# A wait ahead of four expert weight loads, and expert weights split into 4 KB runs

## What was changed

In layer 0 the queue waits, ahead of piece 4, until the four stores to `token_rows` have landed; piece 4 and all that come after it start behind that. Every piece of the experts, in both layers, moves in runs of at most 4096 bytes: four packets for each partition in place of one of 16 KB. The bytes and where they land are the same.

```
+HELD = 4
...
                     if n < RING + 2 and slot == RING + 1:
                         sp.wait_ge(m.route_p, l + 1)
                         sp.wait_ge(m.rows_t, 2 * TL[l])
+                    if l == 0 and n == HELD:
+                        sp.wait_ge(m.hs_w, 16 * TL[0])
                     if n < RING + 2 and slot == RING and l == 1:
                         sp.wait_ge(o_p, HEADS)
-                    sp.dma_start(slot_tile(slot), expert_srcs(l, e)[k]).then_inc(w_in[slot], 16)
+                    sp.dma_start(slot_tile(slot), expert_srcs(l, e)[k], max_dma_last_dim=4 * D).then_inc(w_in[slot], 16)
```

## The computation

```
def _moe(h, router_w, router_b, w_gate, w_up, w_down):
    scores = sigmoid(h @ router_w); sel = scores + router_b
    # best group of 4 experts, then the two best experts in it
    gates = sum(one_hot(idx, 16) * wts[..., None], axis=1)
    for e in range(16):
        a = silu(h @ w_gate[e]) * (h @ w_up[e])      # 1024 -> 512
        out = out + gates[:, e:e + 1] * (a @ w_down[e])   # 512 -> 1024
    return out
```

## Where the time went without the edit

| | |
|---|---|
| time, median of three runs | 1207.09 us |
| the profiled execution | 1200.06 us, span 1198.3 us |
| mean granted TensorE clock | 0.924 |
| busy share | PE 84%, DVE 32%, ACT 23%, POOL 14% |
| DMA | 64661 packets, 308.61 MB, mean 258 GB/s |
| chain that ended last | PE 55%, DMA 24% |
| of it DMA of `ring` from `in_moe_w_up` | 16% |
| of it DMA of `token_rows` | 2% |

### One profiled run, no edit

The page is one execution under the profiler, slowest core; times in us unless marked ns, Lnnn a source line. Parts: engine busy times, 40 slices in busy tenths (PEclk is TensorE's granted clock), DMA queues, the critical chain, the costliest instruction groups (busy, mean ns, idle before and its releaser), DMA issues.

```text
span 1198.3 us, 11997 instructions
## 1 busy us (share of the span) xinstructions
PE 1008.5 (84%) x4600; PEld 479.7 (40%) x4600; DVE 380.6 (32%) x829; ACT 270.2 (23%) x488; POOL 173.7 (14%) x161
## 2 busy tenths in 40 slices
PE   5799998999569999779846999998694998787893
PEld 3244435343434444333323645444383343233333
DVE  1179899212421211111115113335513311011113
ACT  3304554516200100000006102213604000000003
POOL 2005881000031111121110000000001211011000
PEclk9799999999779999998977999999997999898995
DMA  9984635916939999999858111111115799999943
GB/s 319 384 310 144 234 129 211 350 70 253 404 109 347 383 392 411 387 399 400 362 179 331 70 71 71 70 71 71 70 71 182 271 411 407 404 410 404 420 209 109
DMA packets 64661, 308.61 MB, mean 258 GB/s; under 512 B 6424, under 2 KB 6773, under 8 KB 52306
## 3 DMA queue, kind: packets, MB, share of 16 engines
q1 hardware_dynamic: 56192, 290.47, 62.4%
q0 software_dynamic: 6896, 12.86, 3.3%
q10 hardware_dynamic: 1506, 4.36, 0.9%
HBM read 301.31 MB, written 14.73 MB: 264 GB/s over the span
## 4 chain that ended last, share of the span: by engine, by line
PE 55%; DMA 24%; POOL 6%; DVE 4%; ACT 4%; issue 3%; SPq 2%; POOLq 0%; PEldq 0%; DVEq 0%; ACTq 0%
PE ps L753 17%; DMA ring<-in_moe_w_up 16%; PE ps L971 7%; POOL V L559 6%; PE ps L769 5%; PE ps L967 5%; PE ps L944 5%; PE ps L650 4%; PE ps L1028 3%; DMA token_rows<-V 2%; DVE ps L1663 2%; DMA W<-in_moe_w_up 2%; SPq L478 2%; DMA ring<-in_ada_w 2%; PE ps L663 2%
## 5 line engine op out<-in xcount | busy, mean ns | idle before, releaser
L753 PE MATMUL ps<-ring,UB 128*64 128x512 f32 (+1 forms) x1136 | 271.4, 558 | 41.3 <-DMA ring<-in_moe_w_up 31.1
L753 PEld LDWEIGHTS ps<-ring,UB 128*64 128x64 f32 (+1 forms) x1136 | 91.3, 135 | 166.2 <-issue 157.4
L1540 DVE COPY V<-ps 128x384 f32<-128x384 f32 (+1 forms) x32 | 15.7, 491 | 374.9 <-PE ps L650 374.9
L567 POOL DMA_INDIRECT UB<-token_rows,idx x32 | 31.4, 981 | 708.4 <-DVE idx L1463 306.2
L1663 DVE SCALAR_TENSOR_TENSOR ps<-UB,cw,ps 128x512 f32<-128x512 f32 (+1 forms) x174 | 117.0, 707 | 3.3
L907 PE MATMUL ps<-H,ring 128*128 128x512 f32 x256 | 113.6, 602 | 1.8 <-ACT H L1114 1.8
L1147 ACT ACTIVATE V<-ps 64x512 f32<-64x512 f32 (+1 forms) x46 | 24.1, 524 | 365.3 <-PE ps L753 365.3
L769 PE MATMUL ps<-ring,V 128*64 128x512 f32 (+1 forms) x544 | 97.0, 535 | 2.5 <-issue 2.0
L971 PE MATMUL ps<-H,ring 128*128 128x256 f32 (+1 forms) x256 | 88.5, 498 | 6.7 <-ACT H L1114 5.6
L559 POOL TENSOR_TENSOR V<-V,zrow 128x512 f32<-128x512 f32 x60 | 76.4, 1273 | 101.8 <-ACT zrow L1208 93.4
L907 PEld LDWEIGHTS ps<-H,ring 128*128 128x128 f32 x256 | 48.7, 193 | 66.1 <-issue 62.0
(11 more groups left out here) (223 smaller groups left out, 1027.8 us busy)
## 6 DMA issues: line engine op xcount, KB each, us to landing
ring<-in_moe_w_up SPq DMA_DIRECT2D x25, 2048.0 KB, 22.2
ring<-in_moe_w_down SPq DMA_DIRECT2D x24, 2048.0 KB, 25.0
ring<-in_moe_w_gate SPq DMA_DIRECT2D x24, 2048.0 KB, 22.3
ring<-in_ada_w SPq DMA_DIRECT2D x20, 2048.0 KB, 15.9
ring<-in_conv_pw_w SPq DMA_DIRECT2D x6, 2048.0 KB, 18.9
ring<-in_diff_w_qkv SPq DMA_DIRECT2D x6, 2048.0 KB, 17.2
W<-in_moe_w_gate SPq DMA_DIRECT2D x5, 2048.0 KB, 26.8
W<-in_ada_w SPq DMA_DIRECT2D x4, 2048.0 KB, 7.9
```

What stands on the lines that cost most here:

```text
L753: mm = pe.matmul(dst, hT[:, b, k * P:(k + 1) * P][:, half_rows(h)], w[:, k, c * n:(c + 1) * n], start=(k == 0), stop=(k == KC - 1))
```

## Expected

Bounds: the token-row stores' path between routing and layer 0's first expert, then the DMA engines from about 365 us to the experts' end and again in layer 1. 1207 - 14 + 6 = 1199 us, 1185 to 1214 eight times in ten.

## On the chip

The edit saved 0.65% of the run time.

Over 8 runs of each the changed kernel took 1200.59 us (median; 1195.21 to 1204.6) against 1208.89 us, a ratio of 0.9935 with a 95% interval of 0.9909 to 0.9961: 8 us less. The profiled execution of the changed kernel took 1200.02 us, as long as the one of the kernel before, 1200.06 us, so the two traces are compared stage by stage and not by their ends.

A forecast was written before the change was run, and what follows sets the result against it.

The forecast's parts named there:

- 14 us won by the wait: Layer 0, routing to first expert: the first expert, the places it frees and the transfers behind come 14 us earlier.
- 6 us lost by 4 KB runs: DMA-bound stretches of both layers: 4 KB runs cost 6 us, taken from an upper bound of 14 us.
- the last store would land near 314 us: Layer 0 token-row stores: alone on the engines, 2 MB takes 5 us, about 8 with latency, landing near 314 us.
- the index at 318 us: First gather of layer 0: it waits for the index at 318 us and so starts 17 us sooner.
- 3 us more beside the held pieces: First gather of layer 0: meeting the four held weight pieces costs it some 3 us.
- The idle engines: Layer 0, 330 to 360 us: DMA engines only a third busy; the idle third pays for the earlier start.
- a faster gather as a small remainder: DMA-bound stretches: smaller packets let gathers pass sooner, one reason to take 6 us of cost, not 14.
- upper bound of 14: DMA-bound stretches: some 40 pieces in each layer, 168 MB or 415 us, lose at most 14 us.
- a rate of 2 KB runs in a stretch of mixed loads: Profile before: 2 KB runs moved at 375 GB/s of busy engines, against 404 for 16 KB runs.
- 3/7 and up to 3.3%: DMA-bound stretches: with a fixed cost per packet, 4 KB runs lose 3/7 of the 2 KB difference, about 3.3%.
- 1225 us: Strongest way to slower: 4 KB runs reach only 375 GB/s in both layers, 32 us lost against 14 won.

## Afterwards

### Why the prediction was right, and which of its terms were off

The forecast was 1199 us, from 14 us won by the wait and 6 us lost by 4 KB runs; measured were 1200.59 us against 1208.89, ratio 0.9935 (0.9909 to 0.9961). The net of 8 us was met and the wait's mechanism held, but the closeness is in part luck: by the profiles the win was some 12 us (10 by the medians with the wait alone) and the loss some 4, each about 2 us smaller than forecast, and one effect of the 4 KB runs was missed.

**The main cause.** The first expert of layer 0 no longer waits for token-row stores that share the DMA engines with four weight pieces. It starts at 329.75 us instead of 342.66, and 12.0 us sooner when each is counted from its first store's issue (25.3 us after it instead of 37.3), and everything behind follows; with the wait alone, and runs of 16 KB as before, the kernel took 1197.12 us against 1207.07, ratio 0.992. Part is given back, because packets of 4 KB move fewer bytes on full engines (401 GB/s against 410 over 940 to 1140 us): with 4 KB runs in all pieces but the first eight of layer 0, and no wait, the kernel took 1214.16 us against 1206.02, ratio 1.0078.

**The stores and the gather.** The prediction said that the last store would land near 314 us, that the gather would then wait for the index at 318 us, and that it would cost 3 us more beside the held pieces. The held pieces were issued at 313.90 us, when the stores had landed; the index stood at 316.88; the gather took 9.04 us instead of 4.29, so 4.75 us more. The first expert came 12.9 us sooner by the clock of the two profiles, not 14. The idle engines paid, as forecast: between 330 and 360 us they had been 0.33 and 0.32 busy, and are now 0.87 and 0.78. From the first store's issue to the first load of layer 0's results the kernel before took 314.6 us (305.4 to 620.0) in one profile and 318.9 us (303.9 to 622.8) in the other; the changed kernel took 304.5 us (304.5 to 609.0). Against the mean of the two, 316.8, that is 12.3 us, with 10.1 and 14.4 against either alone: as far as two profiles can tell, the early start of 12.0 us stays whole to the end of layer 0.

**What the prediction missed: the 4 KB runs help the stores too.** It counted them a cost, with a faster gather as a small remainder. In fact the two queues share the engines by packets more than by bytes. In the kernel before, over 305 to 335 us (queue: packets, MB, share of 16 engines; q1 carries the weights, q10 the stores):

```profile
q1 hardware_dynamic: 627, 8.96, 73.2%
q10 hardware_dynamic: 576, 2.10, 17.1%
```

The weights' queue and the stores' queue moved nearly as many packets, 627 and 576, but 8.96 MB against 2.10. While both had work the counts were even at every stage: 166 and 165 over 308 to 316 us, 183 and 185 over 316 to 324, 184 and 181 over 324 to 332. If they take turns packet by packet, 2.1 MB of stores in 4 KB packets bring four times as many bytes of weights with them, 10.5 MB together, and at the 418 GB/s of 310 to 330 us that is 25 us, near the 27.9 measured. With weights in 4 KB packets it is 2.1 + 2.1 MB, an estimate of 10 us, near the 12.35 us that 4 KB runs without the wait showed. There, over 306 to 319 us, the counts were 814 and 576 and the bytes 3.20 and 2.10 MB, so the turns were not quite even and the stores took a little longer than the estimate. Nor was it that fewer weights were queued beside the stores: three pieces of 2.1 MB had been issued by 309 us, twice what moved. The Trainium skill, page "DMA: Bandwidth & Descriptors", section "Queues, rings and completion order", says that each DMA engine goes round the queues that have work and drains a whole packet of one before it turns to the next. A packet of that page can hold several descriptors; the profile's counts are of runs. By that rule a queue's share of the bytes is set by the size of its packets, and the traces agree, with 27.44 us for the last store beside weights in 16 KB runs and 12.13 us beside 4 KB runs (no wait in either). The gather, on a third queue, gained less: 11.59 us beside 16 KB runs, 9.04 beside 4 KB, and 9.43 beside 2 KB, so the last halving brought nothing. Over 318 to 327 us of the changed kernel its queue moved 189 packets to the weights' 678, far from even turns; why is not shown. So wait and smaller runs are two remedies for one collision, and they don't add. From the first store's issue to the first expert it took 37.3 us before, 27.8 with the wait alone, 26.8 with the 4 KB runs alone and 25.3 with both. With the smaller runs in the first eight pieces only, and no wait, the kernel took 1198.45 us, ratio 0.9931, the same as the whole change.

**The cost of the runs.** The prediction took it as 6 us of an upper bound of 14, from a rate of 2 KB runs in a stretch of mixed loads. In layer 1, from the last token row store to the last expert output, 16 KB runs took 256.7 us (912.6 to 1169.3) and 257.4 us (919.2 to 1176.6) in the two profiles of before, 256.8 us (905.0 to 1161.8) with the wait alone and 259.2 us (904.6 to 1163.8) with 4 KB in the first eight pieces of layer 0 only. 4 KB runs took 261.0 us (905.3 to 1166.3) in the changed kernel, 261.5 us (909.4 to 1170.9) without the wait and 262.7 us (920.3 to 1183.0) in the kernel with 4 KB in all but the first eight; 2 KB runs took 272.8 us (909.4 to 1182.2). So layer 1 loses 2 to 6 us by 4 KB runs, 4.2 by the means. The 12.3 us won less 4.2 lost is an estimate of 8.1, near the 8.3 us of the medians, though either term is uncertain by some 2 us. The rates were off as well: at 410, 401 and 382 GB/s for 16, 4 and 2 KB, the 4 KB runs had 9/28 of the loss of the 2 KB runs and 2.2% in all, where the prediction had 3/7 and up to 3.3%. The prediction had divided each rate by the engines' busy share (394 by 1.05, 408 by 1.01). Done so, the measured rates are 406, 389 and 364, so the figures of the two kinds don't compare directly; the time follows the undivided ones. It named 1225 us, if 4 KB runs were as slow as 2 KB runs, as the way to a slower kernel, 32 us lost; the wait with 2 KB runs, which is that case, took 1216.12 us, 19.0 us more than the wait with 16 KB runs.

**What stays open.** The cost of the 4 KB runs by the medians alone differs with what they are added to: 8.1 us (ratio 1.0078, 1.0048 to 1.0109) in all pieces but the first eight of layer 0, without the early start, 6 us (0.9981 against 0.9931) between the 4 KB runs in all pieces and in the first eight only, both without the wait, but 0.0015 of ratio, or 1.8 us, between the wait alone (0.992) and the whole change (0.9935). The quicker first gather (9.04 against 11.59 us) sits in the whole change only and can hide some 2 us of the cost there; the rest is not told apart from the width of the intervals. Nor is it settled how much layer 0 pays: no loss is seen between 318.8 us (304.5 to 623.3) with 4 KB in all but the first eight and 318.9 us in the second profile of before, but 4.2 us against the 314.6 us of the first, and 2.9 us between 307.1 us (305.0 to 612.1) with 4 KB everywhere and 304.2 us (306.5 to 610.7) with them in the first eight only, both without the wait.

### What to carry to other kernels

A small store or gather that the critical path waits for should not share the DMA engines with bulk loads prefetched too early: hold the bulk back until it lands, above all where the engines go idle shortly after, as the held bytes then cost little. Where holding isn't possible, cut the bulk into packets no larger than those of the small transfer (4 KB beside 4 KB here; smaller ones were not tried beside the stores), but only the pieces that are in flight beside it; in all others large runs are worth keeping (410 GB/s against 401 here). And when a change has two parts, ask whether both cure the same wait before their gains are added.

### What the runs showed of the hardware that was not expected

Between 340 and 600 us the issue of a weight load on SyncE's queue mostly took 0.33 us with 16 KB runs, and never over 1.43 in the kernel before, 16.7 us for all 40. With 4 KB runs the 40 of the changed kernel took 104.9 us, these among them (timeline of SyncE: start us, us, queue and line, what):

```profile
512.18 7.80 SPq L501 DMA_DIRECT2D ring<-in_moe_w_gate  x1
520.07 0.46 SPq L501 DMA_DIRECT2D ring<-in_moe_w_up  x1
520.63 12.63 SPq L501 DMA_DIRECT2D ring<-in_moe_w_down  x1
533.35 4.95 SPq L501 DMA_DIRECT2D W<-in_moe_w_gate  x1
```

These four took 25.8 us together. The engines were full at that time (0.95 to 1.03 busy over 420 to 600 us), so no run here shows that the slow issue itself cost anything. That the issuer is held because several loads of many packets are outstanding fits the trace, as 2 KB runs took 173.7 us for 39 issues in the same stretch, but it is an inference.
